# The sample's tokens of a feed-forward: matmuls of their own, or columns of the first long tile

**Trace summary.** The page is one execution under the profiler, slowest core; times in us unless marked ns, Lnnn a source line. Parts: engine busy times, 40 slices in busy tenths (PEclk is TensorE's granted clock), DMA queues, the critical chain, the costliest instruction groups (busy, mean ns, idle before and its releaser), DMA issues.

```text
span 1875.9 us, 27268 instructions; the slowest of 8 cores (1854.1 to 1875.9 us)
## 1 busy us (share of the span) xinstructions
PE 1672.6 (89%) x10184; PEld 815.1 (43%) x10184; DVE 910.1 (49%) x1570; ACT 593.2 (32%) x864; POOL 69.8 (4%) x118
## 2 busy tenths in 40 slices
PE   1777988858999999999889899988899999999996
PEld 1335545423444444444344443434334444444443
DVE  1355574654444355343556555654443343453445
ACT  2445554755311111115233333435451111111143
POOL 1110000000000000000000000000000000000000
PEclk9999989979999999999989999999999999999999
DMA  9972479053343336250506730434320301140013
GB/s 178 211 191 49 86 165 218 13 157 96 59 75 59 66 47 118 51 90 1 109 16 133 180 130 23 145 71 158 99 46 1 68 2 34 38 84 15 1 58 124
DMA packets 41893, 162.34 MB, mean 87 GB/s; under 512 B 3328, under 2 KB 15360, under 8 KB 27778
## 3 DMA queue, kind: packets, MB, share of 16 engines
q0 software_dynamic: 17568, 112.87, 29.7%
q1 hardware_dynamic: 24196, 47.73, 7.7%
HBM read 214.07 MB, written 27.72 MB: 129 GB/s over the span
## 4 chain that ended last, share of the span: by engine, by line
PE 71%; DVE 9%; ACT 8%; DMA 7%; issue 5%; DVEq 0%; ACTq 0%; POOL 0%; SPq 0%; POOLq 0%
PE PS L809 71%; DMA Wada<-w_ada 2%; DMA scr_z<-ZT 1%; DVE ST L1554 1%; DMA scr_b<-BBR 1%; DMA Wgo<-scr_wo 1%; ACT L1064 1%; DVE X L1316 1%; DVE VNB L1313 1%; DVE TMh L1316 1%; DVE X L1308 1%; DVE SG L1313 1%; DVE TMf L1316 1%; ACT V L1237 1%; DVE ST L1316 1%
## 5 line engine op out<-in xcount | busy, mean ns | idle before, releaser
L1216 ACT ACTIVATE SGT<-PS 128x512 f32<-128x512 f32 x176 | 104.7, 596 | 687.7 <-PE PS L809 643.3
L1308 DVE TENSOR_TENSOR HID<-SGT,PS 128x512 bf16<-128x512 f32 x176 | 120.7, 687 | 411.7 <-PE PS L809 384.8
L809 PE MATMUL PS<-HID,Wd 128*128 128x512 bf16 (+1 forms) x1440 | 313.7, 374 | 2.9 <-DVE HID L1308 1.7
L1316 DVE SCALAR_TENSOR_TENSOR X<-PS,MOD,X 128x512 f32<-128x512 f32 (+1 forms) x392 | 262.9, 733 | 106.3 <-PE PS L809 106.3
L809 PEld LDWEIGHTS PS<-HID,Wd 128*128 128x128 bf16 x1440 | 139.3, 98 | 166.1 <-issue 8.3
L809 PE MATMUL PS<-Hf,Wg 128*128 128x512 bf16 x704 | 173.1, 390 | 26.2 <-ACT Hf L1120 23.7
L809 PE MATMUL PS<-Hf,Wu 128*128 128x512 bf16 x704 | 168.6, 383 | 0.0
L809 PE MATMUL PS<-Hh,Wg 128*128 128x512 bf16 x704 | 168.3, 382 | 0.0
L809 PE MATMUL PS<-Hh,Wu 128*128 128x512 bf16 x704 | 166.9, 380 | 0.0
L809 PE MATMUL PS<-Hc,Wpw 128*128 128x512 bf16 x512 | 121.6, 398 | 23.9 <-ACT Hc L1120 17.7
L809 PE MATMUL PS<-UM,Wgo 128*128 128x512 bf16 x512 | 122.2, 402 | 15.1 <-DVE UM L1308 4.2
(11 more groups left out here) (206 smaller groups left out, 1561.0 us busy)
## 6 DMA issues: line engine op xcount, KB each, us to landing
Wada<-w_ada POOLq DMA_DIRECT2D x24, 1024.0 KB, 12.0
Wgu<-scr_wu POOLq DMA_DIRECT2D x12, 1024.0 KB, 5.3
Wgo<-scr_wo POOLq DMA_DIRECT2D x12, 1024.0 KB, 5.2
Wg<-w_gate POOLq DMA_DIRECT2D x10, 1024.0 KB, 12.2
Wu<-w_up POOLq DMA_DIRECT2D x10, 1024.0 KB, 12.7
Wd<-w_down POOLq DMA_DIRECT2D x10, 1024.0 KB, 13.2
X<-xp SPq DMA_DIRECT2D x8, 1024.0 KB, 17.6
Wpw<-w_pw POOLq DMA_DIRECT2D x6, 1024.0 KB, 18.1
```

The lines of the kernel that those rows point to most:

```text
L809: ins = pe.engine.matmul(out, lhsT=a, rhs=m, start=(start and i == 0), stop=(stop and i == n - 1))
L1216: a.activation(out=SGT[place][hc % 2], in_=PS[:, b1, :], func=AF.Silu).then_inc(*ACT.did('sg', l, u, t, hc))
L1308: return v.tensor_tensor(out=out, in0=in0, in1=in1, op=op)
L1316: return v.scalar_tensor_tensor(out=out, in0=in0, scalar=s, in1=in1, op0=op0, op1=op1)
```

**Old kernel.**

- time, median of 3 (lowest to highest): 1902.85 us (1878.43 to 2067.87)
- the profiled execution's own time: 1877.4 us
- span of its slowest core (all cores): 1875.9 us (1854.1 to 1875.9)
- TensorE matmuls, busy: 1672.6 us, 89% of the span
- VectorE, busy: 910.1 us, 49%
- ScalarE, busy: 593.2 us, 32%
- chain that ended last: TensorE / VectorE / ScalarE / DMA: 71% / 9% / 8% / 7%
- VectorE, product of 128x512 into HID, mean: 687 ns
- VectorE, product of 128x128 into HFS: 292 ns

**Reference program.**

```python
D_MODEL = 1024; BATCH = 8; SEQ = 2048; DEC_BATCH = 128; DEC_SEQ = 1; D_FF = 2816

def swiglu(h, w_gate, w_up, w_down):
    return (jax.nn.silu(h @ w_gate) * (h @ w_up)) @ w_down

def trunk(x, c, conv_ctx, ...):
    cs = jax.nn.silu(c)
    for i in range(DEPTH):
        mod = cs @ w_ada[i] + b_ada[i]
        sh1, sc1, g1, sh2, sc2, g2 = jnp.split(mod, 6, axis=-1)
        h = modulate(rmsnorm(x, norm_mix_g[i]), sh1, sc1)
        ...
        x = x + g1[:, None, :] * out
        h = modulate(rmsnorm(x, norm_ffn_g[i]), sh2, sc2)
        x = x + g2[:, None, :] * swiglu(h, ffn_w_gate[i], ffn_w_up[i], ffn_w_down[i])
    return rmsnorm(x, final_norm_g), ...
```

**Change tried.** The sample's 16 columns are stored in front of the first long tile, which makes one tile of 528 columns, and this is worked in two sub-tiles of 264: the first holds the 16 sample columns and 248 of the prompt, the second 264 of the prompt. The other three tiles stay at 512. The sample's own stages (`fsgu`, `fsdn`) are gone; its down output is multiplied by the sample's gate in a small product behind each eviction of the first sub-tile. In the first layer the sample's norm moves forward, into the depthwise convolution's second half, and the first two sub-tiles are interleaved with the work that the first tile was interleaved with.

```diff
+NX = NS
+SUBS = ((0, 0, 248, NX), (0, 248, 264, 0), (1, 0, NT, 0), (2, 0, NT, 0), (3, 0, NT, 0))
+NSUB = len(SUBS)
+def width(sub):
+    return SUBS[sub][2] + SUBS[sub][3]
...
-            for t in range(NTI):
+            for sub in range(NSUB):
+                t = SUBS[sub][0]
...
-                    ffn_tile(l, u, t, it % 2, 1, lambda: bg.step(2),
-                             (lambda part, u=u: ffn_sample(l, u, part)) if t == s else None,
-                             lastu and l == 1 and t == NTI - 1)
+                    ffn_tile(l, u, sub, it % 2, 1, lambda: bg.step(1 if sub < 2 else 2))
...
+        if k == 3:
+            for _ in sample_norm('f'):
+                pass
...
     def tick():
-        steps(ln1, 1)
-        if ticks[0] >= 3:
+        if ticks[0] % 2 == 0:
+            steps(ln1, 1)
+        elif ticks[0] >= 6:
             steps(f1, 2)
         ticks[0] += 1
     ffn_tile(0, 0, 0, 0, 0, tick)
+    ffn_tile(0, 0, 1, 1, 0, tick)
     for _ in ln1:
         pass
     finish_half(1)
...
-    ffn_tile(0, 0, 1, 1, 0, lambda: None)
-    sn = sample_norm('f')
+    ffn_tile(0, 0, 2, 0, 0, lambda: None)
     for _ in e_tile(2):
-        steps(sn, 1)
+        pass
...
-                group(PS[:, b1, :], [(wg[:, kc, cols], H[:, kc, :]) for kc in range(KC)]).then_inc(*PE.did('g', l, u, t, hc))
+                if SUBS[sub][3]:
+                    pe.wait_ge(*DVE.at('sn', half))
+                group(PS[:, b1, 0:n], [(wg[:, kc, cols], H[:, kc, :]) for kc in range(KC)]).then_inc(*PE.did('g', l, u, sub, hc))
...
-                    for hc in range(n):
-                        ins = group(PS[:, b, hc * NS:(hc + 1) * NS],
-                                    [(w[:, kc, hc * 128:(hc + 1) * 128], HFS[l][:, kc, :]) for kc in range(KC)])
...
-                for m in range(KC):
-                    ins = group(PS[:, b, m * NS:(m + 1) * NS],
-                                [(W['d', l, u][:, hc, m * 128:(m + 1) * 128], HIDS[:, hc * NS:(hc + 1) * NS])
-                                 for hc in range(n)])
...
-                stt(xc(t, m), PS[:, b, :], modcol(5, m), xc(t, m), ALU.mult, ALU.add).then_inc(*DVE.did('dnx', l, u, t, m))
...
+                x, gs = xc(t, m)[:, c0:c0 + n], SGS[0 if (l, u) == (0, 0) else 1]
+                ins = stt(x, PS[:, b, ns:ns + n], modcol(5, m), x, ALU.mult, ALU.add)
+                if ns:
+                    ins.then_inc(*DVE.did('dnp', l, u, sub, m))
...
+                    ins = tt(gs[:, m, :], PS[:, b, 0:NS], mods(5)[:, m, :], ALU.mult)
+                ins.then_inc(*DVE.did('dnx', l, u, sub, m))
+                if ns and m == KC - 1:
...
+                    tt(XS, XS, gs, ALU.add).then_inc(*DVE.did('xs', l, u))
```

More of the change, by code:

```diff
@@ L92 @@
     NORMS['c', _t] = dict(l=0, half=1, dst=8 * (_t % 2), rs=78.25, tm=(80.25, 82.25), chunks=False)
-    NORMS['f', _t] = dict(l=0, half=2, dst=(16, 0, 8, 24)[_t], rs=(24, 74.5, 74.5, 74.5)[_t],
-                          tm=((26, 30), (76.5, 80.5), (76.5, 82.5), (76.5, 82.5))[_t], chunks=False)
+    NORMS['f', _t] = dict(l=0, half=2, dst=(16, 0, 8, 24.25)[_t], rs=(24.5, 74.5, 74.5, 74.5)[_t],
+                          tm=((26.5, 30.5), (76.5, 80.5), (76.5, 82.5), (76.5, 82.5))[_t], chunks=False)
     NORMS['g', _t] = dict(l=1, half=1, dst=33.5 if _t % 2 == 0 else 0, rs=71.5, tm=(73.5,), chunks=True)
-    NORMS['h', _t] = dict(l=1, half=2, dst=(8, 33.5, 16, 24)[_t], rs=71.5, tm=(73.5,), chunks=False)
+    NORMS['h', _t] = dict(l=1, half=2, dst=(8, 33.5, 16.25, 24.25)[_t], rs=71.5, tm=(73.5,), chunks=False)
 def weight_plan():
@@ L225, in ada, with ffn_tile @@
         emit(('adat', l, j, h))
-    def ffn_tile(l, u, t, hid, place, tick, mid=None, last=False):
+    def ffn_tile(l, u, sub, hid, place, tick):
         n = UNIT_CHUNKS[u]
         for hc in range(n):
-            emit(('gu', l, u, t, hc, bank(), bank(), hid, place))
+            emit(('gu', l, u, sub, hc, bank(), bank(), hid, place))
             tick()
-        if u == NU - 1 and t == NTI - 1:
+        if u == NU - 1 and sub == NSUB - 1:
             free(('g', l, u))
             free(('u', l, u))
[L235 to L249, removed]
+            if l == 1:
+                bg.finish(('fin', NTI - 2))
+                emit(('lstart',))
+                for h, m0 in ((0, 0), (0, 4), (1, 0)):
+                    emit(('ldn', h, m0, [bank() for _ in range(4)], hid))
+                emit(('lsum', 0, bank()))
+                emit(('ldn', 1, 4, [bank() for _ in range(4)], hid))
+                emit(('lrs', 0))
+                emit(('lout', 0))
+                emit(('lsum', 1, bank()))
+                emit(('lrs', 1))
+                emit(('lout', 1))
+                return
         for m0 in (0, 4):
             banks = [bank() for _ in range(4)]
-            emit(('dn', l, u, t, m0, banks, hid))
+            emit(('dn', l, u, sub, m0, banks, hid))
             for mi in range(4):
-                emit(('dnx', l, u, t, m0 + mi, banks[mi], hid))
+                emit(('dnx', l, u, sub, m0 + mi, banks[mi], hid))
                 if mi % 2 == 1:
                     tick()
[L257 to L264, removed]
     def ffn_phase(l, before=None, halves=(), last=None, done=()):
@@ L271, in ffn_phase @@
             lastu = u == NU - 1
-            for t in range(NTI):
-                if u == 0 and t not in done:
+            for sub in range(NSUB):
+                t = SUBS[sub][0]
+                if u == 0 and sub not in done:
                     bg.finish(('f' if l == 0 else 'h', t))
-                if lastu and t > 0 and last is not None:
+                if lastu and sub > 1 and last is not None:
                     last(t - 1)
-                if u > 0 or t not in done:
-                    s = 2 if u == 0 and done else 1
-                    ffn_tile(l, u, t, it % 2, 1, lambda: bg.step(2),
-                             (lambda part, u=u: ffn_sample(l, u, part)) if t == s else None,
-                             lastu and l == 1 and t == NTI - 1)
+                if u > 0 or sub not in done:
+                    ffn_tile(l, u, sub, it % 2, 1, lambda: bg.step(1 if sub < 2 else 2))
                 it += 1
@@ L480, in last0 @@
             bg.add(('g', t), norm(('g', t)))
-    ffn_phase(0, before, [(1, j, h) for j in range(5) for h in (0, 1)], last0, (0, 1))
+    ffn_phase(0, before, [(1, j, h) for j in range(5) for h in (0, 1)], last0, (0, 1, 2))
     bg.finish(('g', 0))
@@ L724, in lay_program @@
     SGT = [[at("SGT", kb, [128, NT]) for kb in kbs] for kbs in ((70.5, 72.5), (49.5, 51.5))]
-    SGS = at("SGS", 32.5, [128, KC * NS])
-    HIDS = at("HIDS", 33, [128, 4 * NS], BF16)
+    SGS = [at("SGS", kb, [128, KC, NS]) for kb in (61.5, 32.5)]
     R = at("R", 57.5, [128, EC, 128])
@@ L732, in lay_program @@
     V = at("V", 8, [128, E])
-    VNB = at("VNB", 16, [128, 4, E], BF16)
-    UMS = at("UMS", 32.25, [128, EC, NS], BF16)
-    VBS = at("VBS", 32.75, [128, EC, NS], BF16)
+    VNB = at("VNB", 16.25, [128, 4, E], BF16)
+    UMS = at("UMS", 32.5, [128, EC, NS], BF16)
+    VBS = at("VBS", 84.25, [128, EC, NS], BF16)
     STT = [at("ST", 33.25 + 0.125 * i, [128, 32]) for i in range(2)]
@@ L745, in norm_out, with hf0 @@
     def norm_out(nid):
+        if nid in (('f', 0), ('h', 0)):
+            return hf0(nid[0])[:, :, NX:NX + NT]
         return at("H" + nid[0], NORMS[nid]['dst'], [128, KC, NT], BF16)
+    def hf0(half):
+        return at("H" + half, NORMS[half, 0]['dst'], [128, KC, NX + NT], BF16)
     def norm_rs(nid):
@@ L756, in lay_program, with hf @@
     SNORM = {'c': (HBS, ST2[:, 0:NS], SA[:, 0:KC, :], 0, 0),
-             'f': (at("HFS", 84.5, [128, KC, NS], BF16), ST2[:, 0:NS], at("T3S", 61.5, [128, KC, NS]), 2, 3),
-             'g': (at("HS", 32, [128, KC, NS], BF16), norm_rs(('g', 0))[:, 0:NS],
+             'f': (hf0('f')[:, :, 0:NS], ST2[:, 0:NS], at("T3S", 83, [128, KC, NS]), 2, 3),
+             'g': (at("HS", 32.25, [128, KC, NS], BF16), norm_rs(('g', 0))[:, 0:NS],
                    norm_tm(('g', 0), 0)[:, 0:KC * NS].rearrange("p (c n) -> p c n", c=KC), 0, 0),
-             'h': (at("HFS1", 32, [128, KC, NS], BF16), norm_rs(('g', 0))[:, 0:NS],
+             'h': (hf0('h')[:, :, 0:NS], norm_rs(('g', 0))[:, 0:NS],
                    norm_tm(('g', 0), 0)[:, 0:KC * NS].rearrange("p (c n) -> p c n", c=KC), 2, 3)}
-    HFS = [SNORM['f'][0], SNORM['h'][0]]
     HS = SNORM['g'][0]
-    def hf(l, t):
-        return norm_out(('f' if l == 0 else 'h', t))
+    def hf(l, sub):
+        t, c0, n, ns = SUBS[sub]
+        half = 'f' if l == 0 else 'h'
+        if t:
+            return norm_out((half, t))
+        return hf0(half)[:, :, NX + c0 - ns:NX + c0 + n]
     names = ['pe_done', 'act_done', 'dve_done', 'pool_done']
@@ L793, in x_there @@
         if l == 'g':
-            return DVE.at('dnx', 0, NU - 1, t, c)
+            return DVE.at('dnx', 0, NU - 1, LASTSUB[t], c)
         return DVE.at('o', t, c)
@@ L912, in tensor @@
             elif k == 'gu':
```

(101 more changed lines are left out.)

97 lines of the change are left out of this document (15 added, 82 removed).

**Outcome.** Change in run time: -0.21%.

The changed kernel took 1874.67 us (median; 1878.6 us before, timed beside it). The ratio is 0.9979 with a 95% interval of 0.9971 to 0.9987, so 3.9 us less (2.4 to 5.4). The forecast was 1,872 us, 1,852 to 1,896. In some executions of either kernel one die shows a lower granted clock and the time is several per cent longer; the ratio leaves these out.

A forecast was written before the change was run, and what follows sets the result against it. TensorE was taken to bound both feed-forward phases: 26.7 us removed against 11.5 us added, about 15 us net, less expected losses, some 7 us off the profiled 1,877.4 us. It forecast 1,872 us, range 1,852 to 1,896.

The forecast's parts named there:

- the removed 16-column matmuls: Both layers' feed-forward phases: 1,056 sample matmuls of 16 columns go, at 25.3 ns each, saving 26.7 us in all.
- the split: First long tile: 1,056 matmuls of 512 columns become 2,112 of 264, 11 ns more a pair, 11.5 us in all.
- VectorE's additional instructions: First feed-forward's opening: twelve halves and eight small ones, fixed 0.16 us each, 3 to 4 us, most perhaps lengthening TensorE's wait.
- the sample's norm in its new place: During the depthwise convolution: nothing stands between the norm's square and its sum, costing 2 to 3 us.
- The named wait: First feed-forward's opening: TensorE's 16.39 us wait for the second tile's normalised input, which VectorE's added instructions may lengthen.
- The way to slower: VectorE falls behind, TensorE waits 1.5 us in each of 24 half tiles, opening grows 8 us: near 1,915 us.
- the forecast's 7: Whole kernel: some 7 us left of about 15 us net saving after the expected losses, against the profiled 1,877.4 us.
- Its pace: Feed-forward phases: TensorE's net saving, 26.7 us of removed matmuls against 11.5 us for the split, about 15 us.
- its named losses: Opening's VectorE instructions 3 to 4 us, sample's norm 2 to 3 us, first layer's first unit 2 us.
- the forecast's term: First layer's first unit: the sample's matmuls covered a wait for the norms, so 2 us of their removal are lost.

**Why the prediction came out right, and what it missed.**

The kernel became 3.9 us faster (ratio 0.9979, 0.9971 to 0.9987), where 7 us had been forecast (1,870 us by the forecast's own sum, 1,872 us as it was stated). The main cause of the outcome: the columns did save what TensorE's pace said (the time that its matmuls alone take), 17.0 us, and 12.7 us of it were lost on balance to waits, nearly all of them in the few places where other engines' work stands beside the half tiles. The largest, 6.8 us, is layer 2's first unit, where the steps of a background norm stand ahead of the half tile's silus; with these steps kept out of the half tiles the kernel went to 0.9923 of before.

- **The pace of TensorE.** The forecast put 26.7 us for the removed 16-column matmuls (25.3 ns each) against 11.5 us for the split, 15 us net. That was right: a matmul of 264 columns takes 112.5 ns where 113.4 had been scaled from 256, the split costs 9.7 us, and the net is 17.0 us. A steady unit of four chunks went from 85.3 to 83.8 us, as its 96 pairs of halves (0.87 us more) and 96 sample matmuls (2.43 us less) ask.

- **The opening of the first layer.** The forecast took off 3 to 4 us for VectorE's additional instructions, in a longer 16.39 us wait for the second tile's input, and 2 to 3 us for the sample's norm in its new place. The size held in part: the stretch of the first two tiles took 3.9 us more, 3.0 us over its pace, and the norm 0.7 us. (The 3.0 us is rough: runs with the same code there gave 107.0, 104.9 and 105.5 us without the change, and 110.9, 110.6 and 110.8 us with it.) The mechanism was wrong. The named wait fell to 14.67 us. What the traces show are two delays on ScalarE. The root of the second tile's norm comes 3.8 us later, behind two silus of the second half tile, and TensorE waits 1.63 and 1.29 us for products in the first half tile; this made 2.1 us. And a table load of 1.28 us that stood ahead of the sample's norm, where TensorE did not wait for it, now stands ahead of the third tile's root: TensorE's wait there grew from 4.62 to 6.04 us, which made 1.9 us. Neither delay was tried by a run. With the eight small sample products left out, the stretch gained only 1.0 us. The sum of the sample's norm did wait 1.57 us for its square, but the wait at the first gate matmul shrank from 2.46 to 0.88 us; with one step put between the square and the sum, the way from the sample's convolution matmuls to the first gate matmul fell by 1.7 us, to 42.33 us, where it took 43.35 before the change.

- **Two microseconds lost in the first unit.** From layer 1's third tile to its third unit, 1.2 us fell short of the pace. The forecast had put 2 us there, since the sample's matmuls had covered a wait for the norms. That term was about right, and the waits fit its reason: those for the fourth tile's norm grew from 0.20 and 2.72 us to 0.51 and 3.52 us.

- **Missed: layer 2's first unit, 6.8 us.** The sum had no term for it. There the fourth tile's norm runs in the background of the first tile. Three of its steps and a table load stood ahead of the second half tile's first silu, which came over 5 us after its gate matmuls; after that each silu stood behind a norm step that waits for VectorE, 2.35 us a turn against TensorE's 1.80 us for a chunk. TensorE waited 5.27 us and then ran part of the next group at the lower clock. With the norm's steps kept out of the half tiles, the tile's 36.8 us fell to 23.5 (2.1 us of this moved into the next tile) and the kernel to 0.9923 of before. The kernel before paid for that norm in the same place: 29.1 us, with a 4.14 us wait, and 20.7 us once the norm started a tile later (1.7 us of this moved on). So the norm's place is worth 11.2 us with the half tiles and 6.7 us without: the half tiles made an older loss worse by 4.5 us. The other 2.3 us of the 6.8 stay when the norm is out of the way; there TensorE still waits 1.73 us for the first half tile's products, whose silus stand behind the gating mixer's last eviction and a table load.

- **Missed: the two-chunk unit of layer 1, 3.1 us.** Sixteen instructions of the gating's preparation, 4.22 us on VectorE, stand ahead of the first half tile's products, and two chunks of a half tile give TensorE 3.6 us of work. It waited 2.75 us. With the preparation moved one unit on, that wait was 0.23 us, but the next stretch took back 2.3 of 2.9 us.

- **Missed: the end, 4.4 us gained beyond the pace.** The sample now ends with the first tile of the last unit, so the sum for its final norm no longer waits 3.05 us, and the groups behind it are not slowed by the lower clock (a granted 0.63 there before). This has nothing to do with columns: in the kernel before, moving the sample's own matmuls to the first tile of that unit brought 0.9971, as much as the whole change.

- **The way to slower** that the forecast named, VectorE falling behind by 1.5 us in each of 24 half tiles, did not come (its terms add up to some 1,910 us, where 1,915 was stated). The steady units of four chunks lose nothing; the long waits stand in three places, each with other work in the queues.

The account, in microseconds: 17.0 less by pace; back 6.8 (layer 2's first unit), 3.1 (two-chunk unit), 3.7 (opening, with the norm ahead of it) and 3.5 (small amounts in the other stretches of both phases); 4.4 less at the end. That leaves 4.3 less, against 3.9 measured. That the forecast's 7 came near was in part luck. Its pace was 2 us too small and its named losses about 3 us too large (some 8 us against 4.9 measured), and unforeseen losses of 6.8, 3.1 and 2.3 us stood against an unforeseen gain of 4.4 us.

What stays open: the small amounts, 3.5 us, were not tried. Nearly all of them stand in few tiles: 1.0 us in the third and fourth tile of layer 1's first unit (the forecast's term), 1.1 us in the tiles of layer 1's last unit in which the mixer's norms begin, and 1.0 us in the two-chunk units, where in layer 2 TensorE waits 0.23 us for a half tile's products though no preparation stands ahead of them. Whether the opening's loss goes when the second tile's root stands ahead of the silus, or when the third tile's table load is made early, was not tried either.

**What to carry to other kernels.**

Small matmuls that ride in a long stream are priced by pace, from the starts of neighbouring groups, and that price held here within 2 us; what decides the rest is every place where other engines' work is interleaved chunk by chunk, because halving a tile halves the time that each interleaved step has to fit into. So list those places (background norms, preparations, table loads), count what stands ahead of each tile's first silu, and compare one turn through the queues with TensorE's time for a chunk. When a norm moves, ask which root pays for its table load afterwards. And when a change also moves when something becomes ready, try that order alone in the old kernel: here it gave 5 us without the change, and the order of one background norm gave about as much again.

**What was unexpected.**

In layer 2 the sample's norm now has to wait until VectorE has finished the last values in memory that it shares with them, and TensorE waits 10.16 us for it where it waited 3.46 us before. Yet the gating mixer did not take longer (463.8 and 462.4 us, with a spread of 9 to 10 us among the cores), and TensorE's idle time before the mixer's output matmuls fell from 15.1 to 8.8 us. That the one wait took the place of the others fits these numbers, but no run tried it.
